# A hybrid decoder step on one core: the rest parts of the last product's weight tiles made by an adding transfer

## What was changed

For tiles 3 to 15 VectorE no longer makes the rest. ScalarE, right behind the rounding, writes the negated rounded tile over the loaded one (`negate_weights`). Then GpSimd's queue issues a transfer that reads the same 1 MB of `w_pg` once more and adds it to what lies in the slot (`accum_op=ALU.add`), so that the slot holds the weight less its rounded part. TensorE waits for that transfer instead of `w_lo_ready`. Three semaphores are used in turn, and GpSimd waits for the transfer of tile m-3 before it issues that of tile m. Tiles 0 to 2 are made as before.

```diff
+TAIL_FIRST = 3
...
+    w_neg_ready = sem("w_neg_ready")
+    rest_loaded = [sem(f"rest_loaded{i}") for i in range(3)]
...
+    def rest_in(t):
+        return rest_loaded[t % 3], 16 * ((t - KD - TAIL_FIRST) // 3 + 1)
...
+        for t in range(KD + TAIL_FIRST, 2 * KD):
+            pool.wait_ge(w_neg_ready, t - KD - TAIL_FIRST + 1)
+            if t >= KD + TAIL_FIRST + 3:
+                pool.wait_ge(*rest_in(t - 3))
+            pool.dma_start(ring_r[:, lo_slot(t), :, :].rearrange("p k c -> p (k c)"), tile_view(t), accum_op=ALU.add)\
+                .then_inc(rest_loaded[t % 3], 16)
         pool.wait_ge(state_out, 16 * 4)
...
-            pe.wait_ge(w_lo_ready, t + 1)
+            if t < KD + TAIL_FIRST:
+                pe.wait_ge(w_lo_ready, t + 1)
+            else:
+                pe.wait_ge(*rest_in(t))
             out = ps[:, n % 3, 0:TOK]
...
+        def negate_weights(t):
+            act.wait_ge(w_hi_ready, t + 1)
+            act.activation(ring_r[:, lo_slot(t), :, :].rearrange("p k c -> p (k c)"),
+                           ring_r[:, hi_slot(t), :, :].rearrange("p k c -> p (k c)").bitcast(F32),
+                           ACT.Copy, scale=-1.0).then_inc(w_neg_ready, 1)
+
         for m in range(KD):
             if m + 3 < KD:
                 round_weights(KD + m + 3)
+                negate_weights(KD + m + 3)
             gate(m)
...
-            if m + 3 < KD:
-                rest_weights(KD + m + 3)
             dve.wait_ge(gate_ready, m + 1)
```

## The computation

```python
    gate = jax.nn.sigmoid(rmsnorm(h, ple_norm_g[l]) @ w_pg[l] + b_pg[l])
    h = h + gate * (p[l] @ w_ple[l])
    return rmsnorm(h, final_g), ...
```

## Where the time went without the edit

| | |
|---|---|
| three runs, us | 1491.99, 1493.45, 1494.37 |
| median, us | 1493.45 |
| the profiled execution's own time, us | 1490.41 |
| its span in the profile, us | 1488.7 |
| TensorE busy, share of the span | 93% |
| VectorE, ScalarE, GpSimd busy | 41%, 15%, 3% |
| DMA, mean over the span | 327 GB/s |

### Profiler output for the unedited kernel

One profiled execution on the slowest core, in us unless ns is written; L12 is line 12 of the kernel. 1 busy time (PEld: TensorE's weight loads), 2 busy tenths in 40 slices (PEclk: granted clock), 3 DMA queues, 4 the chain that ended last, 5 costly groups with the idle time before them and its releaser, 6 DMA issues.

```text
span 1488.7 us, 19036 instructions
## 1 busy us (share of the span) xinstructions
PE 1383.9 (93%) x7574; PEld 806.0 (54%) x7574; DVE 608.9 (41%) x1030; ACT 229.1 (15%) x369; POOL 40.8 (3%) x56
## 2 busy tenths in 40 slices
PE   8999999999989999999999999989999998997995
PEld 7888888899753333333333333333333333333995
DVE  5689645544542232232223222322232223225764
ACT  2000147533200000000000000000000000003552
POOL 0000000000000000000000000000000000000000
PEclk9999999999999999999999999999999999998998
DMA  9553342345769999999999999999999999999341
GB/s 381 218 198 125 113 122 86 142 142 198 270 241 382 422 422 422 422 422 422 422 422 422 422 422 422 422 421 422 421 422 422 422 422 421 422 422 401 143 142 59
DMA packets 72523, 486.26 MB, mean 327 GB/s; under 512 B 8416, under 2 KB 12544, under 8 KB 15120
## 3 DMA queue, kind: packets, MB, share of 16 engines
q1 hardware_dynamic: 71040, 482.98, 79.8%
q0 software_dynamic: 320, 1.59, 0.3%
q10 hardware_dynamic: 1120, 1.09, 0.2%
HBM read 481.06 MB, written 5.65 MB: 327 GB/s over the span
## 4 chain that ended last, share of the span: by engine, by line
PE 51%; DMA 40%; DVE 3%; ACT 3%; issue 2%; SPq 1%; DVEq 0%; ACTq 0%
DMA ring<-in_w_up_dram 39%; PE ps L816 14%; PE ps L625 14%; PE ps L838 5%; PE ps L688 4%; PE ps L689 4%; PE ps L690 4%; PE ps L849 2%; DVE hT L1551 1%; DMA embedding_rows<-ple_stage 1%; PE ps L634 1%; SPq L472 1%; PE ps L776 1%; PE ps L777 1%; PE ps L715 1%
## 5 line engine op out<-in xcount | busy, mean ns | idle before, releaser
L816 PE MATMUL ps<-ring,xwin 128*64 128x512 f32 x1984 | 452.6, 597 | 37.5 <-DMA ring<-in_w_up_dram 37.2
L1551 DVE TENSOR_TENSOR hT<-hT,ps 128x1056 f32<-128x1056 f32 x128 | 160.4, 1254 | 373.3 <-PE ps L849 372.3
L816 PEld LDWEIGHTS ps<-ring,xwin 128*64 128x64 f32 x1984 | 150.5, 136 | 292.7 <-issue 292.7
L838 PE MATMUL ps<-ring,hid 128*64 128x512 f32 x1024 | 233.6, 610 | 18.8 <-DVE hid L1531 18.8
L625 PE MATMUL ps<-xT,ring 128*128 128x264 f32 x1024 | 229.7, 386 | 0.0
L625 PEld LDWEIGHTS ps<-xT,ring 128*128 128x128 f32 x1024 | 194.5, 190 | 33.5 <-issue 0.3
L838 PEld LDWEIGHTS ps<-ring,hid 128*64 128x64 f32 x1024 | 74.6, 140 | 154.1 <-issue 152.7
L849 PE MATMUL ps<-S,ysb 64*128 64x264 f32 x1024 | 148.3, 408 | 1.3 <-issue 0.8
L849 PEld LDWEIGHTS ps<-S,ysb 64*128 64x128 f32 x1024 | 88.4, 186 | 110.9 <-issue 102.3
L1096 ACT ACTIVATE sgl<-ps 64x512 f32<-64x512 f32 x32 | 18.8, 588 | 575.4 <-PE ps L816 575.4
L1543 DVE COPY ysb<-ps 128x512 f32<-128x512 f32 x32 | 22.1, 691 | 181.8 <-PE ps L838 181.8
(11 more groups left out here) (271 smaller groups left out, 1021.1 us busy)
## 6 DMA issues: line engine op xcount, KB each, us to landing
ring<-in_w_gate_dram SPq DMA_DIRECT2D x128, 1024.0 KB, 23.4
ring<-in_w_up_dram SPq DMA_DIRECT2D x128, 1024.0 KB, 25.4
ring<-in_w_down_dram SPq DMA_DIRECT2D x128, 1024.0 KB, 24.1
ring<-in_w_in_dram SPq DMA_DIRECT2D x32, 1024.0 KB, 7.9
ring<-in_w_out_dram SPq DMA_DIRECT2D x16, 1024.0 KB, 4.8
ring<-in_w_pg_dram SPq DMA_DIRECT2D x16, 1024.0 KB, 5.1
hT<-in_x_dram SPq DMA_DIRECT2D x4, 528.0 KB, 5.2
pleT<-embedding_rows SPq DMA_DIRECT2D x1, 2112.0 KB, 21.5
```

The costliest lines, as they stand in the source:

```text
L816: mm = pe.matmul(ps[part * WIN:(part + 1) * WIN, 0, :], window(k), weights(2 * j + part)[:, kk * F:(kk + 1) * F], start=(k == 0), stop=(k ...
L838: mm = pe.matmul(ps[half * WIN:(half + 1) * WIN, 2 + b, :], hid[:, t, :], weights(8 + t)[:, q * 512:(q + 1) * 512], start=(t == 0), stop=( ...
L1551: dve.tensor_tensor(group(hT, g), group(hT, g), ps[:, bank:bank + 4, 0:TOK].rearrange("p (h k) t -> p h k t", h=2), ALU.add)\
```

## Timing with the edit

New time over old: 1.0125, so slower.

The changed kernel takes **1510.04 us** (median of four executions, 1506.28 to 1512.18) against 1492.72 for the kernel before (four executions, 1491.87 to 1494.37). The ratio is 1.0125, with a 95% interval from 1.0103 to 1.0147. By the medians that is +17.3 us and by the ratio +18.7, between 15.4 and 21.9 by the interval; I had forecast +17.5 and 1511. The profiled execution is the shortest of the four: it took 1506.28 us and has a span of 1504.2.

The account below looks back on a forecast made before the run. TensorE and what it waits for bound the last product. Waits of 3.1 us at tile 3 and 13.4 at tiles 4 to 11, 16.5, were taken as +17.5 on 1493.45: 1511 us, 8-in-10 range 1493 to 1548.

Parts of the forecast that it names:

- Freeing VectorE is worth nothing: Last product: removing thirteen subtractions, 29.7 us of VectorE, gains nothing, since all lie beside TensorE's full 5.79 us tiles.
- the negation and the issues are hidden: Thirteen ScalarE negations of 1.90 us keep it at 4.95 of 5.79 us a tile; GpSimd's 0.65 us issues are free.
- The price of an adding transfer: Each GpSimd adding transfer costs the DMA engines two passes of 2.49 us, one read from HBM, one from the slot.
- A tile with a load beside it takes three passes: Adding transfer plus plain load need 7.46 us of the DMA engines against TensorE's 5.79 us per tile.
- Tile 3 waits 2.5 to 3.6 us: TensorE, due at tile 3 at 1396.85 us, waits for the first adding transfer and a load; say 3.1 us.
- Tiles 4 to 11 lose 1.67 each: Eight tiles, each with a load beside its adding transfer, lose 1.67 us each, 13.4 us in all.
- The rival on the clock: Waits lower TensorE's clock: +2 us in all, or +70 if it stays low; chance 0.06 together with slow landing.
- The last tiles lose nothing: Tiles 12 to 15 have no loads beside them: 4.97 us of movement under 5.79, no further wait.
- three passes: Rival: an adding transfer costs three passes or more, stopping tiles 12 to 15 too; +46 us, 1539; chance 0.20.
- a slow landing: Rival: GpSimd's transfers land slowly, 14.5 us a tile with three in flight, some +140 us; chance 0.06 with low clock.
- Landing after about 10 us each: Sign to look for: GpSimd's adding transfers land about 10 us after issue.
- One pass: Rival: adding costs nothing extra, so the transfer is hidden; +0 to 1.5 us, 1493.5 to 1495; chance 0.18.

Follow-up runs that it names:

- e2: Changed kernel without GpSimd's 13 adding transfers, TensorE waiting for the negation instead: 1489.76 us, ratio 0.9992 to the kernel before.
- e1: Changed kernel with GpSimd's 13 transfers copying the tile plainly over the slot, adding nothing: 1491.41 us, ratio 1.0006 to the kernel before.
- e3: Changed kernel with adding transfers only for tiles 4, 6, 8, 10, 12 and 14, VectorE making the other rests: 1493.01 us, ratio 1.0010.
- e4: Changed kernel with adding transfers only for tiles 12 to 15, VectorE making the other rests: 1490.37 us, ratio 1.0000 to the kernel before.
- e5: Changed kernel with SyncE's loads of tiles 6 to 15 cut to a sixteenth, adding transfers whole: 1494.56 us, ratio 1.0026 to the kernel before.
- e7: Changed kernel with two plain copies per tile, to scratch in HBM and over the slot, replacing each adding transfer: 1510.02 us, ratio 1.0131.
- e6: Changed kernel with adding transfers only from tile 6 on, VectorE making the other rests: 1501.07 us, ratio 1.0066 to the kernel before.
- e8: Kernel before with adding transfers for tiles 1 and 2 only, and VectorE's work for tile 0 brought forward: 1492.63 us, ratio 1.0012.
- e9: Kernel before with VectorE's third and fourth addition to hT put ahead of other work, no adding transfer: 1491.32 us, ratio 1.0002.

## Afterwards

### Why the prediction was right, step by step

- **Freeing VectorE is worth nothing; the negation and the issues are hidden.** Shown by e2 (0.9992, with 1 in its interval) and e1. ScalarE's negation took 1.92 us, where 1.90 was put. At tile 3 the margin from the end of the negation to the product's due time was 6.85 us (1388.01 to 1398.91 less 4.05), put at 6.9.
- **The price of an adding transfer, two passes of 2.49 us.** 5.10 us measured; 5.1 to 5.5 in e3, e4 and e5. A plain transfer of GpSimd took 2.88 in e1, so the ratio is 1.8 to 1.9. That two *reads* make it was an argument in the prediction and stays one: e1 and the change have the same traffic with HBM, and e7 shows that two plain passes cost as much (5.16) and lose as much, but no run parts the read of the slot from the addition.
- **A tile with a load beside it takes three passes, 7.46 us.** Tiles 6 to 12 took 7.40, tiles 6 to 11 of e6 7.2 to 7.6, and e5 takes the load away and with it the loss.
- **Tile 3 waits 2.5 to 3.6 us.** It was 4.05, which is 0.45 us above the upper end. From the end of the negation to the landing I had 9.5 to 10.6 us, and it took 10.8. The sum had nothing for the clock behind that wait; a rival had it. The matmuls ran at the lower level of 1.2 GHz for some 5 us (0.61 granted in the mean of 1396 to 1402, 0.82 in 1402 to 1408, and 1.00 in the 6 us before), so that the tile lost 6.79 us in all.
- **Tiles 4 to 11 lose 1.67 each.** Eight tiles were put; seven lost, and they were 6 to 12. As I read it, the longer stop at tile 3 gave the transfers a lead, with which tiles 4 and 5 lost nothing. The rival on the clock had a drop take the place of the next wait, "+2 us in all"; it was so for the one drop that came. 3.1 + 13.4 were put and 6.8 + 11.3 measured, 18.0 against 16.5, and 17.5 with the allowance for a pass above 2.49. So two terms were off in opposite directions. I think that the sum held because the engines were full from the first transfer on (shares of 0.91 to 1.06), so that the amount to be moved fixes the sum and not where the waits fall; no run shows that apart. That the median came within 0.2 us of the forecast is luck: the interval is 6.5 us wide, and 1 us of the 17.5 was an allowance.
- **The last tiles lose nothing.** True from tile 13 on, and shown apart by e4. Tile 12 was put there too and still took 7.4: its transfer (the piece of 17.57 us at 1447.01 in the chain) ran beside the load of tile 15, which leaves when tile 9 ends, at 1448. I had set that load beside tile 11's transfer. A wait in tiles 12 to 15 was to be a sign that I was wrong, from three passes or a slow landing; neither is the reason here.
- **"Landing after about 10 us each".** Wrong: 10.1 at the first, 15.1 in the median, 17.7 at most, and 8.6 in the median of e5, without the loads beside them. So the landing of 15 us is no delay of the single transfer; it comes with the amount in flight. The sum used the landing at tile 3 alone. For the other tiles it allowed 16.7 us, which the longest one exceeded.
- **Rivals.** One pass and three passes are excluded by the 5.10 us; three passes would also have stopped tiles 13 to 15. A slow landing with idle engines is excluded by the full share of 1.03. A clock that stays low is excluded too: it was 1.00 in the tiles behind the start. The Trainium skill, "Collectives: The Full Stack", section "Stop ④ — SDMA + CCE: where bytes move and the add happens", has the add free between reads and write. No run here shows the addition apart. For the whole transfer it is not free: 5.10 us against 2.88.

### What to carry to other kernels

Do not price a transfer by what lands: an adding transfer cost the DMA engines 1.8 to 2 times a plain one here. Compare the sum of passes per step with the step's length on the engine that is full: 5.70 us in 5.79 cost nothing (e1), 7.4 cost the difference in each step. Before work is moved off an engine, ask whether that engine is waited for and whether the receiver is idle there: thirteen transfers where VectorE was not waited for cost 17 us, one where it was gained 1.3 to 4.2. A second one in that place (e8) took the gain back, since ScalarE's negation for it came late.

### What I had not expected of the hardware

- The trace's GB/s do not show the second pass of an adding transfer. At a share of 1.03 or 1.04 they are 283 GB/s (the change) or 199 (e5), and 426 where the same three passes are all plain (e7). The share is the better sign of full engines, though full engines made nothing wait in e5 and e1.
- TensorE's clock fell to the lower level after the wait of 4.05 us at tile 3; it stayed at 1.00 after 2.44 us in e5, 2.38 us in e8 and the waits of 1.1 to 1.6 us in the later tiles and in e6. The length of the wait alone does not decide, though. Behind 2.33 us in e9 it was 0.50 from 1388 to 1391 us, and behind 1.88 us at tile 7 of e7 it fell too (0.61 granted from 1431 to 1434 us, 0.87 from 1434 to 1438).
- GpSimd's issue of an adding transfer took 0.85 us, that of e1's plain one 0.54.
